# Layer 0 of a hybrid decoder trunk: when the convolution's norm products run, in which rounds banded attention's projections stand, and what the cross output projection waits for

## The edit

Three things change. The five products with `rs` move out of `convolution`, run after x0, into a function of their own that runs ahead of b0's eviction. In the order of the fills, q0 of chunks 2 and 3 come earlier (rounds 1 and 4), x0 of chunk 3 goes from round 10 to 11 and b0 of chunk 3 from round 11 to 12, so that round 10 has no fill. And "ca_o" of layer 0 waits for each chunk's own products with the values, instead of for the last one and the sample's row ahead of its first matmul; the wait for the sample's row stands ahead of the second tile, which holds the sample's column.

```diff
-    def residual(stage, l, source, ready, into, chunks=(CH,), hf=0, then=None):
+    def residual(stage, l, source, ready, into, chunks=(CH,), hf=0, then=None, sample_ready=0):
...
+            s.sample_ready = sample_ready if n == 0 else 0
...
-        parts = blocks(width)
+        first_mix, parts = sc.mix, blocks(width)
...
         sc.ring(narrow=False)
+        if l == 0:
+            return [(0, first_mix + len(parts) * (n // 2 + 1)) for n in range(CH)], out.splits[0] + 1
         return [(out.splits[0] + 1, sc.mix)] + [(0, 0)] * (CH - 1)
...
-    order = [(c0, 0), (x0, 0), (b0, 0), (c0, 1), (x0, 1), (q0, 2), (b0, 1), (q0, 3), (c0, 2), (x0, 2), (b0, 2), (c0, 3), (x0, 3), (b0, 3)]
-    rounds = (0, 1, 2, 3, 4, 4, 5, 5, 6, 7, 8, 9, 10, 11)
+    order = [(c0, 0), (x0, 0), (q0, 2), (b0, 0), (c0, 1), (x0, 1), (q0, 3), (b0, 1), (c0, 2), (x0, 2), (b0, 2), (c0, 3), (x0, 3), (b0, 3)]
+    rounds = (0, 1, 1, 2, 3, 4, 4, 5, 6, 7, 8, 9, 11, 12)
...
-    ready = ca(0, splits)
+    ready, sample_ready = ca(0, splits)
     mem_splits = []
-    splits = residual("ca_o", 0, "g", ready, "ffn0", then=lambda: mem_splits.extend(memory_in(1)))
+    splits = residual("ca_o", 0, "g", ready, "ffn0", then=lambda: mem_splits.extend(memory_in(1)), sample_ready=sample_ready)
...
+                    if t == 1 and s.sample_ready:
+                        pe.wait_ge(sem["lo_ready"], s.sample_ready)
...
                 tap(0, y[:, 0:2 * SEG + 1:2 * SEG], u[:, HALO:HALO + 2])
-                link()
-
+
+            def convolution_scaled(c):
+
+                y = buf["c_gate"][:, 0:SLOTS]
                 for g in range(4):
                     dve.tensor_tensor(by_segment(conv_y[c], g), segments(y, g), by_segment(buf["rs"], g), ALU.mult)
                 dve.tensor_tensor(conv_y[c][:, DENSE:SLOTS], y[:, DENSE:SLOTS], buf["rs"][:, DENSE:SLOTS], ALU.mult
...
                 elif s.evict == "b0":
+                    convolution_scaled(s.c)
                     dve.wait_ge(sem["convolved"], s.c + 1)
```

More of the change, by code:

```diff
@@ L120, in __init__ @@
         self.jobs = jobs
-        self.beside, self.pieces, self.scaled = None, 0, 0
+        self.beside, self.pieces, self.scaled, self.sample_ready = None, 0, 0, 0
         self.draw, self.mixes, self.turns, self.what, self.need = draw, mixes, turns, what, need
```

## The computation

```python
def short_conv(upad, w):
    L = upad.shape[1] - (CONV_W - 1)
    return sum(w[i] * upad[:, i:i + L] for i in range(CONV_W))

def even_mixer_prompt(h, w_in, conv_w, sinks, w_out):
    bn, L, _ = h.shape
    bg, cg, xa, q, k, v = jnp.split(h @ w_in, EVEN_SPLITS, axis=-1)
    u = cg * xa
    upad = jnp.concatenate([jnp.zeros((bn, CONV_W - 1, A_WIDTH), u.dtype), u], axis=1)
    ya = bg * short_conv(upad, conv_w)
    ...
    o, lse = band_attn(q, k, v, SWA_WINDOW)
    yb = apply_sinks(o, lse, sinks)
    out = jnp.concatenate([ya, yb.reshape(bn, L, -1)], axis=-1) @ w_out
    ...

def cross_attn(h, mk, mv, w_q, w_o):
    bn, L, _ = h.shape
    q = (h @ w_q).reshape(bn, L, CA_HEADS, CA_HEAD_DIM)
    o, _ = attend(q, mk, mv, jnp.ones((L, mk.shape[1]), dtype=bool))
    return o.reshape(bn, L, -1) @ w_o
```

## The kernel as it stood

| what | before |
|---|---|
| time, median of 3 runs | 1446.32 us (1420.8 to 1515.5) |
| the profiled execution: its own time | 1419.46 us |
| its span, slowest core | 1417.6 us |
| granted TensorE clock, mean of the core | 0.977 |
| TensorE matmuls busy | 1353.6 us (95%) |
| VectorE busy | 497.6 us (35%) |
| ScalarE busy | 435.4 us (31%) |
| GpSimd busy | 376.3 us (27%) |

### Its profile

One profiled execution on the slowest core, in us unless ns is written; L12 is line 12 of the kernel. 1 busy time (PEld: TensorE's weight loads), 2 busy tenths in 40 slices (PEclk: granted clock), 3 DMA queues, 4 the chain that ended last, 5 costly groups with the idle time before them and its releaser, 6 DMA issues.

```text
span 1417.6 us, 23659 instructions; the slowest of 8 cores (1414.3 to 1417.6 us)
## 1 busy us (share of the span) xinstructions
PE 1353.6 (95%) x9662; PEld 1294.9 (91%) x9662; DVE 497.6 (35%) x1329; ACT 435.4 (31%) x900; POOL 376.3 (27%) x172
## 2 busy tenths in 40 slices
PE   5999988999999999999999999999999999999997
PEld 4899977999998899999999999999998778799997
DVE  6656356252244362222211122222344523322211
ACT  7333333353333354322211222223333212221100
POOL 1222211347311338433333333334322100000000
PEclk9999998899999999999999999999999989899999
DMA  6311213226510227422222322222452136277762
GB/s 213 115 43 48 61 31 100 81 71 208 192 46 31 75 75 214 143 75 77 78 68 77 104 75 78 78 62 77 120 186 103 59 123 226 80 214 218 216 209 91
DMA packets 45448, 157.32 MB, mean 111 GB/s; under 512 B 5688, under 2 KB 9152, under 8 KB 43933
## 3 DMA queue, kind: packets, MB, share of 16 engines
q1 hardware_dynamic: 39100, 134.62, 31.3%
q10 hardware_dynamic: 6241, 21.20, 4.6%
HBM read 147.78 MB, written 8.05 MB: 110 GB/s over the span
## 4 chain that ended last, share of the span: by engine, by line
PE 78%; DVE 5%; ACT 2%; issue 1%; POOL 1%; DVEq 0%; ACTq 0%
PE psum L980 69%; PE psum L1054 1%; PE psum L1098 1%; PE psum L1076 1%; PE psum L1037 1%; PE psum L1113 1%; PE psum L1065 1%; POOL w_lo L923 1%; PE psum L1164 1%; DVE p_att L1663 1%; PE psum L1149 0%; PE psum L1174 0%; DVE m_lo L1426 0%; DVE g_lo L1762 0%; DVE ssum_mem L1423 0%
## 5 line engine op out<-in xcount | busy, mean ns | idle before, releaser
L923 POOL TENSOR_TENSOR w_lo<-w_raw,w_hi 128x1024 fp32r<-128x1024 f32 (+1 forms) x162 | 375.5, 2321 | 736.4 <-ACT w_hi L1186 736.2
L980 PE MATMUL psum<-h_hi,w_hi 128*128 128x298 f32 (+3 forms) x1248 | 382.1, 306 | 2.7 <-DVE rs L1775 1.9
L980 PE MATMUL psum<-h_hi,w_lo 128*128 128x298 f32 (+3 forms) x1248 | 378.3, 303 | 0.0
L980 PE MATMUL psum<-h_lo,w_hi 128*128 128x298 f32 (+3 forms) x1248 | 378.0, 303 | 0.0
L980 PEld LDWEIGHTS psum<-h_hi,w_hi 128*128 128x128 f32 x1248 | 236.4, 189 | 4.3 <-DVE rs L1775 2.2
L980 PEld LDWEIGHTS psum<-h_lo,w_hi 128*128 128x128 f32 x1248 | 236.5, 190 | 0.7
L980 PEld LDWEIGHTS psum<-h_hi,w_lo 128*128 128x128 f32 x1248 | 236.5, 190 | 0.5
L1186 ACT ACTIVATE w_hi<-w_raw 128x1024 fp32r<-128x1024 f32 (+1 forms) x162 | 161.5, 999 | 158.3 <-PE psum L980 131.9
L980 PE MATMUL psum<-hq,w_wide 128*128 128x178 f32 x832 | 127.3, 314 | 0.0
L980 PEld LDWEIGHTS psum<-hq,w_wide 128*128 128x128 f32 x832 | 126.0, 189 | 1.2 <-issue 1.2
L980 PE MATMUL psum<-hid_lo,w_hi 128*128 128x298 f32 x352 | 106.1, 302 | 0.0
(11 more groups left out here) (261 smaller groups left out, 2001.6 us busy)
## 6 DMA issues: line engine op xcount, KB each, us to landing
w_raw<-in_w SPq DMA_DIRECT2D x153, 512.0 KB, 3.8
w_wide<-in_w SPq DMA_DIRECT2D x81, 512.0 KB, 4.7
xin<-in_x SPq DMA_DIRECT2D x8, 582.0 KB, 13.1
w_raw<-in_w SPq DMA_DIRECT2D x16, 192.0 KB, 2.4
w_wide<-in_w SPq DMA_DIRECT2D x8, 384.0 KB, 4.2
x<-in_x ACTq DMA_DIRECT2D x1, 2384.0 KB, 14.3
mem<-in_mem ACTq DMA_DIRECT2D x2, 1024.0 KB, 6.0
out_mk<-mk ACTq DMA_DIRECT2D x2, 1024.0 KB, 6.7
```

The lines of the kernel that those rows point to most:

```text
L923: pool.tensor_tensor(buf["w_lo"][:, i % RING, 0:w], buf["w_raw"][:, n % RAW, 0:w], buf["w_hi"][:, i % RING, 0:w].bitcast(F32), ALU.subtrac ...
L980: mm = pe.matmul(out, block_, x[:, kk, a:b], start=(kk == 0 and i == 0), stop=(kk == s.total - 1 and i == len(terms) - 1))
```

## Timing with the edit

Change in run time: -0.72%.

The changed kernel takes 1415.7 us (median of 18 runs, 1414.24 to 1432.74) against 1433.45 us for the kernel before in the same measurement (18 runs, 1420.5 to 1564.01); the ratio is 0.9928, with a 95% interval of 0.9902 to 0.9953. That is faster, by less than 2%.

The account below looks back on a forecast made before the run. TensorE, busy for 95% of the span, was taken to bound the kernel. About 3 us in banded attention and 1.6 us in cross attention made 4.6 us off 1419.5 us, so 1415 us, range 1408 to 1440.

Parts of the forecast that it names:

- the zero: Banded attention: moving the norm products (0.83 us for four) makes peaks earlier where TensorE does not wait, gaining nothing.
- 3 us forecast: Banded attention: the sum of its gains and losses, about 3 us saved.
- The 4.21 us wait: Tail of banded attention: TensorE's wait for ScalarE's copy of transposed probabilities goes, with b0 of chunk 3 in round 12; 4.2 us.
- the price of round 10 without a fill: Round 10: a wait for the peaks like the earlier 2.68 us, less the round's scores and transposes; minus 1.5 us.
- The 2 us given back for the last normalise: Tail of banded attention: b0's eviction now holds up the last normalise; about 2 us lost.
- The stretch at half clock in the tail: Tail of banded attention, clock 0.5 from 240 us on: a shorter tail at half clock returns about 2 us.
- 1.6 us forecast: Cross attention: only the last wait, 1.7 us for the last product's low part, can be covered by six ready chunks.
- The forecast of slower, at 1422 us: Round 10's hole lowers the clock for the next fill, costing 3 to 4 us more; the tail keeps half clock.

## Review

### Why the prediction was right in its time and wrong in its parts

In what follows b0 is the projection that VectorE multiplies with the convolution as it takes it from PSUM, a query unit is one of q0, the norm products are the five multiplications with `rs`, and the tail is the part of banded attention behind the last fill, from about 230 us on.

The main cause of the 5.3 us is time of TensorE saved in three stages, most of it waits that went. The largest saving is in rounds 0 to 9: 2.2 us, from 128.9 to 126.6. It takes the earlier query units, as with them alone put back all of it is lost (128.9), and 0.9 us of it take the moved norm products too (127.5 without them). The earlier start of cross attention's output projection gives 1.9 us, from 25.7 to 23.8, lost again with that part alone undone. The last rounds of banded attention give 1.1 us, from 59.2 to 58.1, and this size is rough: two other kernels with the same last rounds took 58.1 and 56.3.

*The time.* 1415 us was predicted, 4.6 us under before's 1419.5; measured are 1415.7 us and 5.3 us. The range 1408 to 1440 held it. That the total came out so near is luck: two errors of about 2 us cancel.

*Early rounds: priced at nothing, measured 2.2 us.* The step that failed: the moved norm products were said to make peaks earlier where TensorE does not wait. It did wait there, 1.28 us behind b0 of chunk 0 and 1.06 us behind b0 of chunk 2, for ScalarE's copy of the transposed probabilities, which stands behind exponentials, and these behind VectorE's peaks and the products ahead of them. The move of the query units was in no term of the sum at all. With the products alone moved, these two waits went but for 0.20 us, two others (0.79 and 1.03 us) came, and rounds 0 to 9 took 128.9 us as before: the zero was right for that part and its reason wrong. With the query units moved and the products left, 127.5 us; with both, 126.6. A query unit between x0 and b0 gives VectorE a unit's time for the convolution, and with none behind b0 of chunk 1 no unit waits for the tile that b0 holds.

*The tail: 3 us forecast, 1.1 measured.* The terms set for it make 2.7 us, taken as about 3. The 4.21 us wait did go, as forecast. The step that failed is the price of round 10 without a fill: 1.5 us for peaks were set, and 3.60 us came, for the same kind of copy behind the same kind of exponentials as in the tail. With no fill in the round nothing covers that chain, and the granted clock behind the hole fell to 0.72 over 10 us; the sum had no term for that clock. So TensorE's waits from the sample's scores to the output projection fell from 7.1 us only to 6.3 in the median. The prediction had blamed the 4.21 us on b0's eviction; that is a small part of it. In round 10, with no b0 near, peaks and exponentials alone make 3.60 us, and with the products moved alone and GpSimd held back, b0's last step on VectorE took 1.40 us instead of 1.94 and the wait was 3.67. The 2 us given back for the last normalise behind b0's eviction did not come: the waits left in the tail are 0.81, 0.80 and 0.94 us, and before had 0.94, 0.81 and 0.94 us there beside its 4.21. The stretch at half clock in the tail did get shorter, from 15.0 us in the median of the cores to 10.3, but 3.4 to 6.8 us at half clock came around the hole, and on the slowest core (6.8 us) that is more than the tail gave. The single cores of the changed kernel spread from 54.6 to 59.7 us in this stage, in step with their time at half clock; what decides that time was not settled.

*Cross attention: 1.6 us forecast, 1.9 measured.* The mechanism held, TensorE's order lets only the last wait be covered, and that wait (1.66 us) is gone. What was not priced: with this part alone undone, the granted clock in the 5 us behind the wait was 0.66 against 1.00 in the changed kernel, and 7 of 8 cores then took 1.5 us more for the stretch that begins with the projection.

*The other side.* The forecast of slower, at 1422 us, was a hole in round 10 that lowers the clock while the tail keeps its half clock. By the prediction's own terms (4.2 and 1.6 us saved, 2, 1.5 and 3 to 4 lost) it makes 1420 to 1421 us. The hole came (3.60 us, 0.72 behind it, and 0.50 in the tail from 240 us on), and still the time fell, since the tail's 4.21 us went and the other two savings lie in other stages.

*What the moved products are worth.* 0.9 us in rounds 0 to 9, and nothing that the times show: with the products alone put back the kernel is within 0.1 us of the changed one. By themselves they made the kernel slower, by 3.3 us in the medians of few runs (ratio 1.0058, interval 1.0001 to 1.0116). The cause of the new waits is shown: the fifth product ran into GpSimd's subtraction in chunks 1 and 3 and took 2.45 to 2.50 us instead of 0.30; with GpSimd held back until the products were done it took 0.30 us, TensorE's waits of 1.03 and 3.1 us became none and 0.95, and the medians, of three runs each, fell by 4.8 us. In the changed kernel the standstill is still there in chunk 1 (2.49 us), with no wait of TensorE for b0's tile behind it, and gone in chunk 3 (0.31 us).

### What to carry to other kernels

Price every part of a change on the waits of its own stage: the list of TensorE's waits before had 2.3 us in rounds 1 to 9 that two of the parts acted on, and the prediction looked only at the tail and at cross attention. A round without a fill cost 3.60 us here, the chain from peaks to copied probabilities less what TensorE had in that round, so take its price from the longest wait for that chain elsewhere in the trace (4.21 us), not from a shorter one. When VectorE work is moved in time, look at what GpSimd does at the new place: an operation with two SBUF inputs that was 0.3 us there can become one of 2.5.

### What the runs showed of the hardware

A VectorE product with both inputs in SBUF stood still while GpSimd subtracted two SBUF tensors: 0.30 us became 2.45 to 2.50, ending 0.17 us after GpSimd. The row counts the standstill as busy time, so only the mean of the form tells. The same shows in before: the low part of b0's product (`g_lo<-val,g_hi`, 596 columns) took 0.78 us when clear of GpSimd and 2.13 us when issued within a subtraction. The product that reads PSUM and SBUF (`val<-psum,conv_y`) took 0.47 us a tile while GpSimd ran. The Trainium skill, "SBUF — State Buffer", section "Who interferes with whom", states this rule: a VectorE instruction with two SBUF inputs contends with a GpSimd instruction that reads SBUF, and one with at most one SBUF input, outside the two-port performance modes, does not. The trace agrees, with 2.49 us against 0.30, and 0.47 for the product that reads PSUM.

With the cross attention's output projection alone waiting as before, the granted clock fell behind the wait of 1.66 us, which has shorter ones just ahead of it, on 7 of 8 cores from its full to its half level (2.4 and 1.2 GHz): rows of the projection's matmuls went from 0.30 to 0.45 us, and the stretch took 1.5 us more. The same waits do not always cost that: in before the clock fell behind the wait on 2 cores, on 3 others already behind the shorter waits of 1.07 and 0.60 us, and on 3 not at all. In the four kernels without the wait of 1.66 us the clock fell at the start of the projection on none of 32 cores; behind the shorter waits it still fell on 4 of them.
